# A written sequence of ticks for the first three steps of a two-layer decoder trunk

**Profile.** The page is one execution under the profiler, slowest core; times in us unless marked ns, Lnnn a source line. Parts: engine busy times, 40 slices in busy tenths (PEclk is TensorE's granted clock), DMA queues, the critical chain, the costliest instruction groups (busy, mean ns, idle before and its releaser), DMA issues.

```text
span 2470.1 us, 59006 instructions; the slowest of 8 cores (2445.4 to 2470.1 us)
## 1 busy us (share of the span) xinstructions
PE 2084.2 (84%) x23313; PEld 1308.9 (53%) x23560; DVE 1664.2 (67%) x3344; ACT 1267.3 (51%) x2659; POOL 103.7 (4%) x213
## 2 busy tenths in 40 slices
PE   0638575899989989798997989999999999989887
PEld 0426353657555655555564565757565655554433
DVE  3387888868674948557594866768696959674513
ACT  1343544565654737455473746565665657462302
POOL 1100000010100000000000000000000000000000
PEclk9858686899999999899998999999999999999999
DMA  9949495899999786978679685857466645743563
GB/s 253 244 155 274 141 285 158 238 230 268 226 201 238 199 203 138 226 196 211 175 177 236 173 233 137 254 149 223 117 210 186 199 138 162 215 137 96 159 182 106
DMA packets 259138, 478.50 MB, mean 194 GB/s; under 512 B 25184, under 2 KB 76256, under 8 KB 257248
## 3 DMA queue, kind: packets, MB, share of 16 engines
q1 hardware_dynamic: 239008, 419.65, 57.3%
q0 software_dynamic: 17776, 52.97, 13.9%
q10 hardware_dynamic: 2080, 2.10, 0.3%
HBM read 467.53 MB, written 86.51 MB: 224 GB/s over the span
## 4 chain that ended last, share of the span: by engine, by line
PE 55%; ACT 15%; DVE 14%; DMA 11%; issue 4%; SPq 1%; DVEq 0%; POOL 0%; another core or an unknown queue 0%; ACTq 0%; POOLq 0%
PE PS L108 55%; DMA wbf<-wbf 7%; ACT L80 5%; DVE FFN L91 3%; DMA FFN<-ada_w 2%; ACT E L80 2%; ACT RX L80 2%; ACT SG L80 2%; DVE RX L88 2%; DVE NST L91 1%; DMA wbf<-wts 1%; DVE NSQ L88 1%; DVE U L91 1%; ACT U L80 1%; SPq L1912 1%
## 5 line engine op out<-in xcount | busy, mean ns | idle before, releaser
L108 PE MATMUL PS<-H,wbf 128*128 128x512 bf16 x2640 | 650.2, 384 | 97.5 <-DMA wbf<-wbf 46.0
L108 PE MATMUL PS<-HBF,wbf 128*128 128x256 bf16 x3456 | 433.9, 282 | 37.2 <-DMA wbf<-wbf 13.0
L108 PEld LDWEIGHTS PS<-H,wbf 128*128 128x128 bf16 x2816 | 249.1, 98 | 359.2 <-issue 60.2
L108 PEld LDWEIGHTS PS<-HBF,wbf 128*128 128x128 bf16 x3456 | 333.3, 101 | 107.4 <-issue 22.5
L108 PE MATMUL PS<-FFN,wbf 128*128 128x512 bf16 x1337 | 309.1, 380 | 17.5 <-DVE FFN L91 9.2
L88 DVE TENSOR_TENSOR FFN<-SG,PS 128x512 bf16<-128x512 f32 x176 | 120.6, 685 | 160.6 <-PE PS L108 154.4
L108 PEld LDWEIGHTS PS<-FFN,wbf 128*128 128x128 bf16 x1408 | 134.6, 98 | 158.1 <-DVE FFN L91 10.2
L83 ACT CAST RX<-PS 128x384 bf16<-128x384 f32 (+1 forms) x160 | 71.6, 447 | 237.6 <-PE PS L108 237.6
L108 PE MATMUL PS<-RX 64*64 64x64 bf16 (+1 forms) x6144 | 159.5, 194 | 38.4 <-DVE RX L88 23.1
L108 PEld LDWEIGHTS PS<-RX 64*64 64x64 bf16 x6144 | 126.0, 110 | 124.0 <-issue 62.4
L100 DVE CAST RX<-PS 128x384 bf16<-128x384 f32 (+1 forms) x160 | 82.7, 517 | 151.2 <-PE PS L108 150.8
(11 more groups left out here) (207 smaller groups left out, 3653.1 us busy)
## 6 DMA issues: line engine op xcount, KB each, us to landing
wbf<-wbf SPq DMA_DIRECT2D x1088, 256.0 KB, 5.3
wbf<-wts POOLq DMA_DIRECT2D x202, 256.0 KB, 8.7
FFN<-ada_w SPq DMA_DIRECT2D x96, 512.0 KB, 7.2
xmid<-XO SPq DMA_DIRECT2D x16, 1024.0 KB, 7.5
FFN<-xmid SPq DMA_DIRECT2D x64, 256.0 KB, 6.4
xend<-FFN SPq DMA_DIRECT2D x32, 256.0 KB, 11.0
XN<-xend SPq DMA_DIRECT2D x8, 1024.0 KB, 14.2
XO<-xend SPq DMA_DIRECT2D x8, 1024.0 KB, 8.6
```

Source lines behind the costliest of these rows:

```text
L108: return self.on(self.eng.matmul(*a, **k))
```

**Starting point.**

| what | value |
|---|---|
| time, median of 3 (lowest, highest) | 2471.72 us (2465.99, 2478.93) |
| the profiled execution | 2471.66 us, span 2470.1 us |
| spans of the 8 cores | 2445.4 to 2470.1 us |
| TensorE matmul, busy | 2084.2 us (84%) |
| VectorE, busy | 1664.2 us (67%) |
| ScalarE, busy | 1267.3 us (51%) |
| chain that ended last | TensorE 55%, ScalarE 15%, VectorE 14%, DMA 11%, issue 4% |

**Reference program.**

```python
for l in range(2):                                   # D_MODEL 1024, SEQ 2048
    sh1, sc1, g1, sh2, sc2, g2 = split(silu(c) @ ada_w[l] + ada_b[l])
    h = rmsnorm(x, norm1_g[l]) * (1 + sc1) + sh1
    p = h @ w_in[l]                                  # 1024 x 3456
    y = concat(rglru(p_a), hgrn2(p_b), rwkv7(p_c)) * mix_beta[l]   # 256 | 384 | 384 columns
    x = x + g1 * (y @ w_out[l])
    h = rmsnorm(x, norm2_g[l]) * (1 + sc2) + sh2
    x = x + g2 * ((silu(h @ ffn_w_gate[l]) * (h @ ffn_w_up[l])) @ ffn_w_down[l])   # 2816 wide
return rmsnorm(x, final_g)
```

**Change tried.** The steps 0, 1 and 2 take their sequence from a second table, `FRONT`, which has no `gu`, `dh` or `fin`; its three strings (TensorE, ScalarE, VectorE) are the same. All other steps keep `ORDER`. The load of the residual block in step 2 is issued at position 27 of the weight stream instead of 24. Three waits on the norm's staging buffers name the last ScalarE read of each buffer (`LAST_NST`), and VectorE's convolution waits on group A's output of the step before, which is its own work.

```diff
--- before.py
+++ after.py
@@ -229,11 +229,38 @@
         "a2 dh b2*2 a2 out dh out norm out norm b2 dh*2 a2 dh norm b2*2 out dh*3 norm b2 norm*2 dh out*2 a2 "
         "dh b2 norm out dh*2 out dh norm dh a2 b2 dh out norm b2 dh*2 out b2 dh a2*2 b2*2 out*2 a2 dh b2*2"),
 }
+
+FRONT = {
+    "PE": (
+        "ab ci ab scan ab scan ab ci scan ab ci scan*4 ci scan h2 scan*4 h2 scan*5 h2 ab ci scan ab scan ci "
+        "scan ab h2 scan ci scan*2 h2 ci*2 scan ci scan ab scan*4 ci h2 scan h2 scan ci scan*3 ab*2 ci scan*3 "
+        "ci scan ci ab scan*2 ci*2 scan h2 scan*3 ab scan h2 ab scan*2 cp b2*3 cp b2 out*2 cp b2 cp out b2*2 "
+        "norm b2 out*2 b2*2 a2 out b2 out b2 out norm out*2 a2 out norm b2 out a2 b2 norm b2*2 norm out*2 b2 "
+        "a2 b2 out norm b2 out cp out b2 norm a2 b2*2 a2 b2*2 norm out a2 b2 norm out norm a2 b2 out b2*2 a2 "
+        "out norm out a2 cp"),
...
+}
+
 ADA_GROUPS = {0: 24, 1: 24, 2: 32}
 AB_PROJ = {0: (0, 1), 1: (2, 3), 2: (7, 8), 4: (9, 13), 7: (14, 15), 10: (4, 5), 11: (6, 10), 12: (11, 12)}
 CI_PROJ = {0: (25, 26), 1: (19, 20), 3: (21, 16), 4: (17, 18), 7: (22, 23), 10: (24,)}
 PAIRS = ((9, 10), (3, 4), (5, 0), (1, 2), (6, 7), (8,))
 OUT_PROJ = {10: (0, 1), 11: (2, 3), 13: (4, 5), 14: (6, 7)}
+
+LAST_NST = (6, 7, 5)
 D_PART = ((0, 4), (4, 8), (8, 11))
 
 
@@ -265,7 +292,8 @@
 def merged(threads, engine):
 
     names = []
-    for word in ORDER[engine].split():
+    order = FRONT if threads.get("ab", (NS,))[0] < 3 else ORDER
+    for word in order[engine].split():
         name, _, k = word.partition("*")
         if name in threads:
             names += [name] * int(k or 1)
@@ -1388,9 +1416,9 @@
             if j >= 3:
                 dve.wait_ge(*n_act.of("h", s, j - 3))
             elif s >= 3:
-                dve.wait_ge(*n_act.of("h2", s - 3, 5 + j))
+                dve.wait_ge(*n_act.of("h2", s - 3, LAST_NST[j]))
             elif s:
-                dve.wait_ge(*n_act.of("h", s - 1, 5 + j))
+                dve.wait_ge(*n_act.of("h", s - 1, LAST_NST[j]))
             dve.scalar_tensor_tensor(NST[j % 3][:], XN[:, j, :], ADA[l][:, j:j + 1], RSTD[:], ALU.mult, ALU.mult).then_inc(*n_dve.up(s, j))
             if j in (2, 5):
                 yield
@@ -1407,6 +1435,8 @@
         yield
         yield
         dve.wait_ge(*a_act.of("xa", s))
+        if s:
+            dve.wait_ge(*a_dve.of("y", s - 1))
         for cc in range(2):
             dve.tensor_scalar(U[:, cc, :], XA[:, cc, 0:TB], col(f"conv_w{l}", cc * 4), col(f"conv_b{l}", cc), ALU.mult, ALU.add).then_inc(*a_dve.up("c0", s, cc))
         for j in range(1, 4):
@@ -1554,9 +1584,9 @@
             if j >= 3:
                 dve.wait_ge(*n_act.of("h2", b, j - 3))
             elif b + 2 < NS:
-                dve.wait_ge(*n_act.of("h", b + 2, 5 + j))
+                dve.wait_ge(*n_act.of("h", b + 2, LAST_NST[j]))
             elif b:
-                dve.wait_ge(*n_act.of("h2", b - 1, 5 + j))
+                dve.wait_ge(*n_act.of("h2", b - 1, LAST_NST[j]))
             dve.scalar_tensor_tensor(NST[j % 3][:], XO[:, j, :], ADA[l][:, 8 + j:9 + j], RSTD[:], ALU.mult, ALU.mult).then_inc(*n_dve.up("ffn", b, j))
             yield
         yield
@@ -1897,7 +1927,7 @@
                     sp.dma_start(out=xblk(mid_d[(s - 2) // NTB], s - 2), in_=XO[:]).then_inc(*st_x.up(s - 2))
                 if i == 14 and s + 1 < NS:
                     load_xn(sp, s + 1)
-                if i == 24 and 2 <= s <= NS:
+                if i == (27 if s == 2 else 24) and 2 <= s <= NS:
                     sp.wait_ge(*st_x.of(s - 2))
                     load_xo(sp, s - 1)
                 if i < count:
```

More of the change, by code:

```diff
@@ L231 @@
 }
+FRONT = {
[6 rows of a table added]
+        "out norm out a2 cp"),
+    "ACT": (
[5 rows of a table added]
+        "out norm out a2 cp"),
+    "DVE": (
[5 rows of a table added]
+        "out norm out a2 cp"),
+}
 ADA_GROUPS = {0: 24, 1: 24, 2: 32}
```

**Forecast.** VectorE, busiest in steps 1 and 2, leaves 43.1 us idle there; without about 21.0 us of late weights, about 22 us remain. Half of that plus some 2 us gives 13 us off 2470: 2459 us, range 2440 to 2476 us.

**Effect.** Faster: a run takes 0.52% less time than it did.

| what | before | after |
|---|---|---|
| time, median of 20 runs each (lowest) | 2479.0 us (2465.99) | 2462.53 us (2448.93) |
| ratio, undisturbed runs alone | 1 | 0.9948, 95% interval 0.9926 to 0.9971 |
| the profiled execution, and its span | 2471.66, 2470.1 us | 2472.97, 2471.4 us |
| spans of the 8 cores, mean | 2458.4 us | 2455.7 us |
| first matmul of the FFN, mean of the 8 cores | 473.2 us | 457.6 us |

What follows compares the result with a forecast made beforehand.

Steps and rivals of the forecast that it cites:

- Step 0 was given nothing: Step 0, 178 us: VectorE waits for adaLN weights and first weights, which no sequence removes; gain of nothing.
- Steps 1 and 2 were to give 13 us: Steps 1 and 2: half of about 22 us of room, plus some 2 us of smaller gaps, is won.
- more even filling of the recurrence: Recurrence of steps 1 and 2: ab and ci ticks spread over all of it feed the starved VectorE; within the 13 us.
- Late weights at the start of step 1 would stay: Start of step 1: weight loads issued behind adaLN loads keep about 21.0 us of waits (7.97 + 13.02).
- The way to the other side: Steps 1 and 2: TensorE waits for late weights without scan work, each loses 8 us: 2488 us; slower by over 0.5%: 0.10.
- The stricter waits cost nothing: The changed waits name work that is long done in most steps; cost of nothing.

**Why the size was right and the place was wrong.**

The forecast was 2459 us and a gain of 13 us, 0.5%. Measured are 2462.53 us and a ratio of 0.9948, which is 13 us. That the two agree is luck: a gain in step 0 that the forecast ruled out stands in for most of the one that it expected in steps 1 and 2. With the new sequence in step 0 alone the FFN starts 14.2 us earlier, of the 15.6 us of the whole change.

- **Step 0 was given nothing. This is the step that failed.** The forecast for the first 178 us said that VectorE, 91.58 of 178 us busy, waits there for adaLN weights and first weights, "which no sequence removes". With the new sequence in step 0 alone the FFN starts 14.2 us earlier (459.0 us beside 473.2 us, means of the cores), and the kernel is at 0.9961 (0.9935 to 0.9988) of before. The bytes and the full DMA engines up to 130 us are the same; what changed is which work VectorE has while they arrive. Between 100 and 140 us it was busy 13.47 us before and 22.35 us after. A share of DMA time of 0.83 over a whole step says that the step has a part that waits for DMA, not that the whole of it does: its last 60 us are paced by VectorE (52.27 of 61 us busy), and they begin when VectorE gets the work of ci, the thread that projects group C.
- **The main cause of the measured gain** is the sequence of the first half of step 0, in two things at once. The last three weight pairs of ab, the thread that projects groups A and B, stood ahead of ci's last three weights and now stand behind them, so that AA, the tile that VectorE's long remainder of ci's work begins with, is ready at 116.6 us instead of 130.7 us. And because the weight stream's last chunks lie later in the sequence, SyncE, whose queue is shared by both kinds of loads, issues the 23rd adaLN load at 89.3 us instead of 104.5 us (and the two behind it earlier too), so that its tick doesn't hold VectorE ahead of ci's work. With the new first half of step 0 alone the FFN starts 11.3 us earlier; with that same half and the adaLN loads put back to their old positions in the weight stream, 0.8 us earlier; with the new positions of these loads alone, 2.2 us later. The second half of step 0 alone brought 0.4 us. These are starts of the FFN, one execution of each kernel, with a scatter of some 3 us; of the times of the whole kernel, that with the new step 0 alone (0.9961) and one with four ab ticks moved behind ci's (0.9965, 0.9943 to 0.9987) are faster beyond their intervals. With the old positions of the adaLN loads AA was there at 117.6 us, and the operation that needs it started at 126.4 us, behind the adaLN tick of 123.9 us: VectorE held ready work behind a waiting instruction. The Trainium skill, "PSUM — Partial Sum Buffer", section "Engine vs sequencer instructions", says that VectorE's queue is a strict FIFO; the traces agree, by these numbers.
- **Steps 1 and 2 were to give 13 us, and gave 3 to 8 us.** The mechanism, more even filling of the recurrence, is borne out in direction: from the end of step 0 to shortly before step 3 VectorE was idle for 42.9 us and is idle for 34.5 us, for the same work. With the new sequence in these two steps alone, the time from the end of step 0 to step 3's first copies is 263.2 us, where it was 273.3 us. But 2 to 3 us are given back before the FFN: from that copy to the first FFN matmul it takes 16.4 to 16.8 us behind the new sequence, and 13.8 to 14.4 us behind the old one in all eight kernels that have it. Of the 13 us there remain 7.8 us with the old step 0 ahead of these steps, and 3.0 us with the new one; the whole kernel's ratio of 0.9987 (0.9953 to 1.002) with the new steps 1 and 2 alone doesn't prove even that. Alone the two parts start the FFN 14.2 us (step 0) and 9.2 us (steps 1 and 2) earlier, and together 15.6 us, so part of what each brings is the same room; which part, what takes the 2 to 3 us (the residual block's later load in step 2 wasn't tried by itself), and which ticks in steps 1 and 2 make the gain, stays open.
- **Late weights at the start of step 1 would stay.** Right in kind: the two waits were 7.97 and 13.02 us for weights, and are 7.00 us for a weight and 9.68 us for an adaLN load.
- **The way to the other side**, that a step opening with ab and ci starves TensorE behind the late weights and loses 8 us in each of steps 1 and 2, didn't happen: these steps together are 3 to 8 us shorter.
- **The stricter waits cost nothing.** No run took them away alone; the kernel with the old sequence in all steps that keeps them, and has only the adaLN loads of step 0 moved, is at 0.9998 (0.9971 to 1.0025), so the two together cost nothing that shows.
- **From 457.6 us to the end** the profile of after shows nothing of the gain: 15.6 us at the FFN's start are 2.7 us in the mean of the spans. In that execution cores 0 and 1 were each granted a clock of 0.83 from 440 to 520 us and of 0.81 from 520 to 600 us (core 0 before: 0.94 and 1.00). Whether the change has a part in that, no run shows; the timed executions have the 13 us.

**What to carry to other kernels.**

A stretch whose DMA engines are full can still be shortened by the sequence, when it ends in a stretch of another engine: ask what that engine could do while the bytes come, and put the inputs of the longest remaining thread first. When two streams of loads share one in-order issuing queue, a change of one stream's order also moves the other's issue times; check both, since here either alone left the FFN's start within 2.2 us of where it was. Putting the important thread wholly first isn't the answer either: its own cross-engine waits then hold what stands behind it (12.8 us of TensorE here).

**What the runs showed of the hardware.**

With the DMA engines full (shares of 0.93 to 1.08), an adaLN load of 512 KB took 18.30 us on the chain of before, and 20.23 us on that of the kernel with the new first half and the old pace, beside a median of 7.2 us over the whole kernel: issued earlier by 13 to 16 us, it brought the tick forward by only 6 to 10 us. (With the new first half and its own pace one took 24.75 us on the chain, from 85.86 us on.)

In the profile of after, cores 0 and 1 had the lower clock of 0.83 and 0.81 for 160 us, while cores 2 and 3 of the same die had 0.95 to 0.99 in the same windows.

The kernel with the new second half of step 0 starts the FFN within 0.4 us of before, and its whole time came out 0.5% longer, by three executions in which a core was granted 0.918 to 0.927; the other four, with 0.932 and more, lie within 3.2 us of before's median. Beside the ratio, the start of a later stage is the sharper measure of a change at the front.
